# Per-head sums of squares as two passes of the bulk format, and three projections that wait for their operand by eighths

## The diff under test

The squares of a head unit are no longer one float32 tile. ScalarE writes their high part as fp32r into the last tile of an operand that is free at that time, VectorE squares the same data in float32 and subtracts the high part to get the low part. TensorE adds two products with an fp32r `bones` (copied once from `bones_in` at the start) into the same bank. Squaring is put at the start of a step on ScalarE and behind the copy out of PSUM on VectorE. Where a head sum is put between products and no part of gated linear attention is, it goes behind the 13th product of the unit rather than the 10th. The projections `w_gla_branch` and `w_out_o` (in three stretches) that waited in `operands_ready` for their whole operand now wait inside `products` for each eighth.

```diff
@@ -211,13 +211,14 @@
-        bones = sb("bones", [P, P])
+        bones = sb("bones", [P, P], F32R)
...
+        bones_in = arena[:, 16800:16800 + P]
...
@@ -458,6 +460,11 @@
         def normed(n):
             return first_operand if n == 0 else second_operand
 
+        def head_squares(u):
+
+            hi, lo = first_operand if units[u][5][0] in ("a", "b") else second_operand
+            return hi[:, KD - 1, :], lo[:, KD - 1, :]
+
         block = ctx.enter_context(nc.Block())
 
 
...
@@ -632,11 +639,10 @@
 
                 kind, which = units[u][0], units[u][5]
                 s, t = stage[:, u % 2, :], tmp[:, u % 2, :]
-                if u in EVACU and kind != "turn":
+                if u in EVACU and kind not in ("turn", "head"):
                     act.wait_ge(evacuated, EVACU[u] + 1 + more)
                 if kind == "head":
 
-                    nc.scalar.activation(t, s, ACT.Square).then_inc(head_sq, 1)
                     act.wait_ge(head_sum, HEADU[u] + 1)
                     nc.scalar.activation(t, XB, ACT.Ln, bias=eps, scale=1.0 / 64).then_inc(act_step, 1)
                     act.wait_ge(act_step, chain.up())
@@ -658,6 +664,10 @@
                     act.wait_ge(act_step, chain.up())
                     nc.scalar.copy(first_operand[0][:, which, :], t).then_inc(up_hi, 1)
 
+            def square_head(u):
+                act.wait_ge(evacuated, EVACU[u] + 1)
+                nc.scalar.activation(head_squares(u)[0], stage[:, u % 2, :], ACT.Square).then_inc(head_sq, 1)
+
             def gate(u):
 
                 t = tmp[:, u % 2, :]
@@ -833,6 +843,8 @@
                     act.dma_start(near_bias, a["near_bias"].rearrange("p (h k) -> p h k", h=HEADS)).then_inc(rpb_in, 16)
                 last = first(NORMS[ORDER[name] + 1][0]) - KD
                 for u, prev, parts in steps[name]:
+                    if prev is not None and units[prev][0] == "head":
+                        square_head(prev)
                     if u is not None:
                         split_hi(u + 2)
                     if u == steps[name][0][0]:
@@ -967,6 +979,15 @@
                             dve.tensor_tensor(s[:, 0:8, :], g[:, 56:64, :], r[:, 56:64, :], ALU.mult)
                             s, g, r = s[:, 8:64, :], g[:, 0:56, :], r[:, 0:56, :]
                     dve.tensor_tensor(s, g, r, ALU.mult).then_inc(evacuated, 1)
+
+            def square_head(u):
+                s, t = stage[:, u % 2, :], tmp[:, u % 2, :]
+                hi, lo = head_squares(u)
+                dve.wait_ge(evacuated, EVACU[u] + 1)
+                dve.tensor_tensor(t, s, s, ALU.mult).then_inc(dve_step, 1)
+                dve.wait_ge(dve_step, chain.up())
+                dve.wait_ge(head_sq, HEADU[u] + 1)
+                dve.tensor_tensor(lo, t, hi.bitcast(F32), ALU.subtract).then_inc(head_low, 1)
 
             def post(u, f=0):
 
@@ -1364,6 +1385,8 @@
                         dve.wait_ge(norm_rstd, ORDER[name] + 1)
                     if prev is not None:
                         evacuate(prev)
+                        if units[prev][0] == "head":
+                            square_head(prev)
                     soon = any(part[0] == "gla" for part in parts)
                     first_posted = soon and prev is not None and units[prev][0] == "copy"
                     if first_posted:
@@ -1445,6 +1468,7 @@
             b0 = VEC["branch_gate_bias"][0]
             dve.tensor_scalar(nbias[:, :], vec[:, b0:b0 + 16], -1.0, None, ALU.mult).then_inc(vec_ready, 1)
 
+            dve.tensor_copy(bones[:, :], bones_in).then_inc(bones_ready, 1)
             q_norms = vec[:, VROWS:VROWS + 6].rearrange("p (a b) -> p a b", b=2)[:, :, 0]
             dve.tensor_scalar(q_norms, q_norms, E ** -0.5, None, ALU.mult).then_inc(dve_step, 1)
             dve.wait_ge(dve_step, chain.up())
@@ -1465,6 +1489,9 @@
             mix0, gla_branch0 = UNIT_OF["mix", "w_out", 0, 0], UNIT_OF["branch", "w_gla_branch", 0, 0]
             heads_before = {UNIT_OF["branch", "w_attn_branch", 0, 0]: "dil", UNIT_OF["down", "w_out_e_2", 0, 0]: "win",
                             UNIT_OF["down", "w_out_e_2", 512, 0]: "near"}
+
+            outputs_before = {UNIT_OF["down", "w_out_o_2", 0, 0]: 0, UNIT_OF["down", "w_out_o_2", D, 0]: 8,
+                              UNIT_OF["down", "w_out_o_2", D + 4 * P, 0]: 12}
             norm_before = {first(n[0]): i for i, n in enumerate(NORMS)}
 
             def products(u, n0, n1, hi, lo, more=0):
@@ -1479,6 +1506,12 @@
                     if u in heads_before and part == 0:
 
                         pe.wait_ge(att_lo, done_items(heads_before[u], k + 1))
+                    if u in outputs_before and part == 0:
+
+                        pe.wait_ge(ret_out, outputs_before[u] + k + 1)
+                    if u == gla_branch0 and part == 0:
+
+                        pe.wait_ge(gl_out, k + 1)
                     if u == mix0 and part == 0:
 
                         pe.wait_ge(posted, gla_branch0 + k + 1)
@@ -1511,8 +1544,13 @@
                         mm = pe.transpose(XB[:, P * t:P * t + P], src, ident[:, :])
                     mm.then_inc(turned, 1)
                 else:
+                    if HEADU[u] == 0:
+                        pe.wait_ge(bones_ready, 1)
+                    hi, lo = head_squares(u)
                     pe.wait_ge(head_sq, HEADU[u] + 1)
-                    pe.matmul(XB, bones[:, :], tmp[:, u % 2, :], start=True, stop=True).then_inc(head_sum, 1)
+                    pe.matmul(XB, bones[:, :], hi, start=True, stop=False)
+                    pe.wait_ge(head_low, HEADU[u] + 1)
+                    pe.matmul(XB, bones[:, :], lo, start=False, stop=True).then_inc(head_sum, 1)
 
             def ret(h, part):
                 q, k, v = r_q[h % 2], r_k[h % 2], r_v[h % 2]
@@ -1727,18 +1765,6 @@
 
             PARTS = {"ret": ret, "att": att, "bias": nothing, "lg": lg, "gla": gla, "decays": decays, "mask": mask,
                      "shared_bank": shared_bank}
-            def operands_ready(u):
-
-                names = units[u][:4]
-                if names == ("branch", "w_gla_branch", 0, 0):
-                    pe.wait_ge(gl_out, 8)
-                if names == ("down", "w_out_o_2", 0, 0):
-                    pe.wait_ge(ret_out, 8)
-                if names == ("down", "w_out_o_2", D, 0):
-                    pe.wait_ge(ret_out, 12)
-                if names == ("down", "w_out_o_2", D + 4 * P, 0):
-                    pe.wait_ge(ret_out, 16)
-
             def mark(i, n, total, lead):
 
                 if i == 0:
@@ -1760,13 +1786,12 @@
                             operand = hi[:, k0:, :], lo[:, k0:, :]
                         else:
                             operand = normed(ORDER[name])
-                        operands_ready(u)
 
                     soon = any(part[0] == "gla" for part in parts)
                     shared = [("shared_bank", prev)] * (prev in shared_before)
                     between = parts + shared if soon else shared + parts
                     n = len(between) + 1
-                    lead = 10 if shared and not soon else 0
+                    lead = 0 if soon or not shared else 13 if units[prev][0] == "head" else 10
                     for i, part in enumerate(between):
                         if u is not None:
                             products(u, mark(i, n, total, lead), mark(i + 1, n, total, lead), *operand)
```

More of the change, by code:

```diff
@@ L238, in build @@
         head_sq, up_hi, gate_abs = sem("head_sq"), sem("up_hi"), sem("gate_abs")
+        head_low, bones_ready = sem("head_low"), sem("bones_ready")
         gate_ln, gate_log, gate_exp = sem("gate_ln"), sem("gate_log"), sem("gate_exp")
@@ L512, in _ @@
             done(pool.memset(const[:, 1:2], GN_EPS))
-            done(pool.memset(bones[:, :], 0.0))
+            done(pool.memset(bones_in, 0.0))
             for i in range(2):
-                done(pool.memset(bones[64 * i:64 * i + 64, 64 * i:64 * i + 64], 1.0))
+                done(pool.memset(bones_in[64 * i:64 * i + 64, 64 * i:64 * i + 64], 1.0))
             done(pool.memset(ident[:, :], 0.0))
```

## What the kernel has to compute

```python
def rms_norm(x, g):
    xf = x.astype(jnp.float32)
    y = xf * lax.rsqrt(jnp.mean(jnp.square(xf), axis=-1, keepdims=True) + EPS)
    return (y * g.astype(jnp.float32)).astype(x.dtype)
...
q = rms_norm(q, gq)
k = rms_norm(k, gk)
```

## Where the time went without the edit

| what | value |
|---|---|
| time, median of 3 runs | 2444.79 us (2444.31 to 2444.92) |
| time of the profiled execution | 2444.86 us |
| span of the profiled execution | 2443.1 us |
| TensorE products (PE) busy | 2402.8 us, 98% |
| TensorE weight loads (PEld) busy | 1895.4 us, 78% |
| VectorE (DVE) busy | 1255.3 us, 51% |
| ScalarE (ACT) busy | 929.3 us, 38% |
| GpSimd (POOL) busy | 135.6 us, 6% |
| chain that ended last | PE 90%, DVE 5%, ACT 4%, issue 1% |
| of it on the products of the units (line 1486) | 79% of the span |

### Profiler output for the unedited kernel

The page is one execution under the profiler, slowest core; times in us unless marked ns, Lnnn a source line. Parts: engine busy times, 40 slices in busy tenths (PEclk is TensorE's granted clock), DMA queues, the critical chain, the costliest instruction groups (busy, mean ns, idle before and its releaser), DMA issues.

```text
span 2443.1 us, 31952 instructions
## 1 busy us (share of the span) xinstructions
PE 2402.8 (98%) x12692; PEld 1895.4 (78%) x12692; DVE 1255.3 (51%) x1794; ACT 929.3 (38%) x1447; POOL 135.6 (6%) x195
## 2 busy tenths in 40 slices
PE   8999999999999999999999999999999999999999
PEld 6777777787888888876678888887777776888887
DVE  5445444877653433556664334355655556534433
ACT  5344463446342332446654223342322223522321
POOL 3000000000000000052220000000000000100000
PEclk9999999999999999999999999999999999999999
DMA  4222212222323333321033233232222212333322
GB/s 147 76 67 68 70 53 95 79 70 62 112 86 95 105 93 94 103 87 44 27 96 104 86 97 105 91 94 69 78 64 75 86 48 65 113 96 107 99 86 77
DMA packets 60633, 205.72 MB, mean 84 GB/s; under 512 B 7249, under 2 KB 7249, under 8 KB 60386
## 3 DMA queue, kind: packets, MB, share of 16 engines
q1 hardware_dynamic: 59760, 202.93, 26.8%
q10 hardware_dynamic: 754, 1.14, 0.2%
HBM read 201.94 MB, written 2.10 MB: 84 GB/s over the span
## 4 chain that ended last, share of the span: by engine, by line
PE 90%; DVE 5%; ACT 4%; issue 1%; POOL 0%; DMA 0%; POOLq 0%; SPq 0%; ACTq 0%; DVEq 0%
PE psum L1486 79%; PE psum L1533 2%; PE psum L1515 1%; PE psum L1526 1%; ACT arena L722 1%; PE psum L1511 1%; PE psum L1612 1%; PE psum L1606 1%; PE psum L1583 1%; PE psum L1565 1%; ACT whi L629 1%; DVE arena L1167 0%; DVE cols L1173 0%; DVE wlo L938 0%; DVE stage L969 0%
## 5 line engine op out<-in xcount | busy, mean ns | idle before, releaser
L1486 PE MATMUL psum<-hhi,whi 128*128 128x512 f32 x1640 | 650.6, 397 | 15.0 <-DVE wlo L938 8.8
L1486 PE MATMUL psum<-hlo,whi 128*128 128x512 f32 x1640 | 656.0, 400 | 0.0
L1486 PE MATMUL psum<-hhi,wlo 128*128 128x512 f32 x1640 | 644.7, 393 | 0.0
L1486 PE MATMUL psum<-uhi,whi 128*128 128x512 f32 x1392 | 553.0, 397 | 4.0 <-DVE hlo L1014 1.6
L1486 PE MATMUL psum<-ulo,whi 128*128 128x512 f32 x1392 | 550.5, 395 | 0.0
L1486 PE MATMUL psum<-uhi,wlo 128*128 128x512 f32 x1392 | 545.9, 392 | 0.0
L938 DVE TENSOR_TENSOR wlo<-raw,whi 128x1024 fp32r<-128x1024 f32 (+1 forms) x399 | 465.5, 1167 | 61.2 <-ACT whi L903 31.6
L1486 PEld LDWEIGHTS psum<-hhi,whi 128*128 128x128 f32 x1640 | 309.1, 188 | 84.8 <-issue 15.3
L1486 PEld LDWEIGHTS psum<-hhi,wlo 128*128 128x128 f32 x1640 | 309.3, 189 | 70.5 <-issue 6.8
L1486 PEld LDWEIGHTS psum<-hlo,whi 128*128 128x128 f32 x1640 | 309.6, 189 | 69.5 <-issue 8.2
L903 ACT CAST whi<-raw 128x1024 fp32r<-128x1024 f32 x190 | 199.7, 1051 | 351.9 <-PE psum L1486 351.9
(11 more groups left out here) (198 smaller groups left out, 1656.2 us busy)
## 6 DMA issues: line engine op xcount, KB each, us to landing
raw<-in_packed_dram SPq DMA_DIRECT2D x359, 512.0 KB, 3.5
raw<-in_packed_dram SPq DMA_DIRECT2D x40, 256.0 KB, 2.6
x<-in_xt_dram SPq DMA_DIRECT2D x8, 256.0 KB, 7.3
out_dram<-x SPq DMA_DIRECT2D x8, 256.0 KB, 2.0
arena<-in_near_bias_dram ACTq DMA_DIRECT2D x1, 1024.0 KB, 5.6
vec<-in_vec_dram ACTq DMA_DIRECT2D x1, 44.0 KB, 3.9
arena<-in_gla_gate_up_dram ACTq DMA_DIRECT2D x1, 32.0 KB
arena<-in_gla_gate_bias_dram ACTq DMA_DIRECT2D x1, 2.0 KB
```

Of the source, the lines that this page charges most:

```text
L1486: mm = pe.matmul(g, w[:, u % 4, k, :], v[:, k, :], start=n == 0, stop=n == 3 * kt - 1)
```

## On the chip

Change in run time: -0.39%.

| | before | changed |
|---|---|---|
| time, median of 7 runs | 2444.92 us (2443.41 to 2445.32) | 2435.14 us (2433.37 to 2435.97) |
| span of the profiled execution | 2443.1 us | 2433.4 us |
| TensorE busy | 2402.8 us | 2390.0 us |
| VectorE busy | 1255.3 us, 51% | 1314.3 us, 54% |
| mean granted clock (1 is TensorE's full speed) | 0.998 | 0.998 |

The ratio is 0.9961, with a 95% interval of 0.9950 to 0.9972: 9.8 us faster, where 18 to 19 us had been forecast.

The account below looks back on a forecast made before the run. The prediction took TensorE, busy for 98% of the span, to set the time. Savings of 15 + 4 + 2 us less 3 us of new waits gave 18 us, so 2426 us, with 2419 to 2435 as the range.

Parts of the forecast that it names:

- Each head sum is 0.41 us shorter, 15 us over 37 sums: On TensorE, two bulk products (0.46 us) replace a float32 head sum of about 0.87 us: about 15 us off the path.
- TensorE's waits ahead of the head sum shrink by 4 us: TensorE's six waits for ScalarE's square, 8.0 us, lose 4 us: square ahead of weight cast, sum three products later.
- The projections that wait by eighths save 2 us: The retention projection's one 3.1 us wait, for its last eighth, saves 2 us; the other two waits next to nothing.
- New waits cost 3 us: VectorE's square and subtraction, about 0.69 us each ahead of its weight split, and later attention parts: 3 us allowed.
- The way to the slower side: Attention stages: late VectorE costs 26 us against 21 gained, ending near 2450 us; slower by over 0.2% had chance 0.03.

## Afterwards

### Why the prediction was wrong

It had the direction right and the savings at or below their size, and missed a loss of about half the gain: 2426 us was forecast, with 2419 to 2435 as the range, and 2435.14 us was measured.

- *Each head sum is 0.41 us shorter, 15 us over 37 sums.* Right in size: a head sum takes 0.45 us on TensorE rather than 0.87, as long as its second pass does not wait.
- *TensorE's waits ahead of the head sum shrink by 4 us.* Somewhat too little: the wait for ScalarE's square fell from 8.0 to 2.1 us.
- *The projections that wait by eighths save 2 us.* Somewhat too little: alone in the kernel before they saved 3.7 us (2441.07 against 2444.81 us, interval about 1.5 to 6.1 us), and the wait of 3.1 us is gone.
- *New waits cost 3 us, since VectorE is 51% busy and weights are split two units ahead.* This is the step that failed. The two units of slack belong to the weight split, but in VectorE's order the reciprocal of the softmax sums stands behind that split, and it has no such slack: GpSimd scales the probabilities with it and TensorE turns them in the same step. In the step that was read GpSimd had been done about 1.1 us before TensorE came. The change made the reciprocal 1.74 us later (3.47 rather than 1.73 us after the start of the copy out of PSUM), and TensorE waited ahead of the turning for 9.0 us in 10 times, against 1.5 us before. With the 5.0 us for the low part of the squares, the new waits came to about 12.5 us instead of 3.
- *The way to the slower side was TensorE waiting about 0.7 us for the low part of the squares at each of the 37 sums, 26 us.* This wait came too, in 10 of the 37 sums and 0.39 to 0.59 us each, 5.0 us by the distance of the starts. The engine that was late was the right one, but the larger loss was in something else that it did late.

These sizes together (15.5 + 5.9 + 3.7 - 12.5) would make the kernel 12.6 us faster, and 9.8 us were measured; the 3 us between them were not traced.

The main cause of the measured outcome: the change moved work ahead of the weight split on two engines, and with the split the reciprocal of the dilated attention came late, so that of the gain in the stage of 24 head sums next to nothing was left. At its last scaling the changed kernel was 0.2 us ahead of the kernel before. With that one reciprocal put between the new subtraction and the split, and nothing else changed, it was 8.7 us ahead there, the wait for GpSimd fell from 9.0 to 2.6 us (in the dilated attention from 7.6 to 1.6 us), and the kernel took 2425.30 us.

The lateness had two possible sources, which can hide each other. Taking VectorE's added work away left the wait at 10.3 us, since ScalarE now squared ahead of casting the weights and VectorE stood idle 1.63 us for the cast; with the cast first again as well, the wait was 1.6 us and the kernel took 2421.45 us (both without the low part of the squares). So ScalarE's new order was enough by itself. That VectorE's work would have been enough too is read from the changed kernel, where the subtraction ended at 171.73 us and the cast at 171.87 us; it was not tried. The new place of the head sum, behind the 13th product rather than the 10th, is not the cause: with the 10th the kernel took 2436.24 us.

### What to carry to other kernels

Slack belongs to an operation, not to an engine: when work is put ahead of something on an engine's queue, look at everything behind it in that queue, down to the smallest instruction (here a reciprocal of 0.16 us), and ask which one has the least time to spare. When taking a suspected cost away changes nothing, look in the trace for a second cause that ends at the same moment before dropping the first. A saving on the engine that bounds the kernel also takes time away from the chains that ran beside it: in the step that was read TensorE came to the turning 4.35 us after the start of the copy out of PSUM rather than 4.58. And a wait is best sized by the distance of the starts: the idle time between records gave the low part 1.5 us, the starts 5.0 us.

### What the runs showed of the hardware

VectorE's operations with two inputs in SBUF and GpSimd's scaling held each other up. With the reciprocal put ahead of the new square and subtraction, VectorE's subtraction of 0.69 us, begun 0.62 us into a scaling by GpSimd, took 1.83 us and ended 0.55 us after it, and the scaling, begun while VectorE squared, took 1.90 rather than 1.47 us; in the kernel at 2425.30 us a weight split of 1.23 us beside a scaling took 2.52 us. The Trainium skill ("SBUF — State Buffer", section "SBUF: two separate sides") says that the two engines' shared pair of ports is an exclusive lock, held for a whole instruction, also against a VectorE operation with two SBUF inputs where GpSimd reads SBUF. The trace agrees, to within about 0.2 us: 2.52 us is 1.45 us to the end of the scaling and 1.07 us after it, against 1.23 us alone. In this kernel that decides where a small instruction may stand: with the same reciprocal one place earlier, ahead of the new square and subtraction, the collision fell on the operation that TensorE waited for, and the kernel took 2435.96 us, no less than the changed kernel's 2435.14 us.
